# Second block's attention: head by head, or by pairs of heads, between the tiles of a projection

## The edit

The scores of a pair are issued as first product of both heads, then second product of both, after one wait. The transposes of a pair's weights (six) now stand together behind every even tile of zc from 12 to 26, and the sums over the values of a pair together behind every even tile from 14 to 28, ahead of the next pair's transposes. Their order within the pair is: first product of both heads, second product of both. No instruction of VectorE or ScalarE is changed.

```diff
--- before.py
+++ after.py
@@ -1145,18 +1145,20 @@
 
             project_split("zk", x2, 12, after_zk, ((x_lo, 6), (x_lo, 8)), two_pairs)
 
-            def scores(n):
-                i, b = n // 2, HD * (n % 2)
+            def scores(i):
                 kt = i // 4
-                if n == 0:
+                if i == 0:
                     pe.wait_ge(at["nrm"], 10)
                     pe.wait_ge(v_cp, 1)
-                if n >= 4:
-                    pe.wait_ge(at["sce"], n - 3)
-                bank = 4 + n % 4
-                mm(ps[:, bank, 0:P], qk[b:b + HD, 2 + i, 0:P], qk[b:b + HD, kt, 0:P], start=True, stop=True)
-                mm(ps[:, bank, P:3 * P], qk[b:b + HD, 2 + i, P:S], qk[b:b + HD, kt, :],
-                   start=True, stop=True).then_inc(at["sc"], 1)
+                if i >= 2:
+                    pe.wait_ge(at["sce"], 2 * i - 2)
+                for e in range(2):
+                    b, bank = HD * e, 4 + (2 * i + e) % 4
+                    mm(ps[:, bank, 0:P], qk[b:b + HD, 2 + i, 0:P], qk[b:b + HD, kt, 0:P], start=True, stop=True)
+                for e in range(2):
+                    b, bank = HD * e, 4 + (2 * i + e) % 4
+                    mm(ps[:, bank, P:3 * P], qk[b:b + HD, 2 + i, P:S], qk[b:b + HD, kt, :],
+                       start=True, stop=True).then_inc(at["sc"], 1)
 
             def after_zg(k):
                 if k == 0:
@@ -1168,38 +1170,41 @@
                                                     vfm[:, i, tt * P:(tt + 1) * P], ident)
                     m.then_inc(v_tr, 1)
                 if k >= 6:
-                    scores(2 * (k - 6))
-                    scores(2 * (k - 6) + 1)
+                    scores(k - 6)
 
             project_split("zg", x2, 8, after_zg)
 
-            def pv(n):
-                i, b = n // 2, HD * (n % 2)
-                kv = (2 * (i // 4) + n % 2) * HD
-                pe.wait_ge(at["tre"], n + 1)
-                if n % 2 == 0 and i >= 2:
+            def pv(i):
+                pe.wait_ge(at["tre"], 2 * i + 2)
+                if i >= 2:
                     pe.wait_ge(at["gs"], i - 1)
-                o = ps[b:b + HD, 6 + i % 2]
-                p = ptr[:, n % 2]
-                mm(o[:, 0:S], vtok[:, 0, kv:kv + HD], p[:, 0:2 * P], start=True, stop=False, skip_group_check=True)
-                mm(o[:, P:S], vtok[:, 1, kv:kv + HD], p[:, 2 * P:3 * P], start=False, stop=True,
-                   skip_group_check=True).then_inc(at["pv"], 1)
-
-            def after_zc(k):
-                if k < 6:
-                    scores(4 + 2 * k)
-                    scores(5 + 2 * k)
-                n = k - 12
-                if 0 <= n < QH:
-                    if n % 4 == 0:
-                        pe.wait_ge(at["pr"], n // 4 + 1)
-                    if n >= 2:
-                        pe.wait_ge(at["tre"], n - 1)
+                for e in range(2):
+                    kv = (2 * (i // 4) + e) * HD
+                    mm(ps[HD * e:HD * e + HD, 6 + i % 2, 0:S], vtok[:, 0, kv:kv + HD], ptr[:, e, 0:2 * P],
+                       start=True, stop=False, skip_group_check=True)
+                for e in range(2):
+                    kv = (2 * (i // 4) + e) * HD
+                    mm(ps[HD * e:HD * e + HD, 6 + i % 2, P:S], vtok[:, 1, kv:kv + HD], ptr[:, e, 2 * P:3 * P],
+                       start=False, stop=True, skip_group_check=True).then_inc(at["pv"], 1)
+
+            def turn_weights(i):
+                if i % 2 == 0:
+                    pe.wait_ge(at["pr"], i // 2 + 1)
+                if i:
+                    pe.wait_ge(at["tre"], 2 * i)
+                for n in range(2 * i, 2 * i + 2):
                     for e in range(3):
                         m = nc.tensor.transpose(ps[:, 4 + n % 2, e * P:(e + 1) * P], prob[:, n, e * P:(e + 1) * P], ident)
                     m.then_inc(at["tr"], 1)
-                if 1 <= n <= QH:
-                    pv(n - 1)
+
+            def after_zc(k):
+                if k < 6:
+                    scores(2 + k)
+                i = (k - 12) // 2
+                if k % 2 == 0 and 1 <= i <= QH // 2:
+                    pv(i - 1)
+                if k % 2 == 0 and 0 <= i < QH // 2:
+                    turn_weights(i)
 
             project_split("zc", x2, 32, after_zc)
```

## What the kernel has to compute

```python
h = rms_norm(x, norm_gain[i])
z = h @ w_in[i]
q, k, v, g_attn, c_b, c_c, c_h, g_conv = jnp.split(z, SPLITS, axis=-1)
q = partial_rope(rms_norm(q, q_norm_gain[i]), pos)
k = partial_rope(rms_norm(k, k_norm_gain[i]), pos)
y_attn = sliding_window_attention(q, k, v, attn_sinks[i]) * jax.nn.silu(g_attn)
y_conv = c_b * short_conv(c_c * c_h, conv_w[i]) * jax.nn.silu(g_conv)
x = x + jnp.concatenate([y_attn, y_conv], axis=-1) @ w_out[i]

def sliding_window_attention(q, k, v, sinks):
    ...
    scores = jnp.einsum('bnqhgd,bnkhd->bnhgqk', qb, kb, ...) * (HEAD_DIM ** -0.5)
    scores = jnp.where(mask[None, :, None, None], scores, NEG_INF)
    ...
    m = jnp.maximum(jnp.max(scores, axis=-1, keepdims=True), sink)
    e = jnp.exp(scores - m)
    probs = e / (jnp.sum(e, axis=-1, keepdims=True) + jnp.exp(sink - m))
    out = jnp.einsum('bnhgqk,bnkhd->bnqhgd', probs.astype(v.dtype), vb)
```

## The kernel as it stood

| What | Value |
|---|---|
| time, median of 3 runs | 1977.8 us (1977.33 to 1982.95) |
| profiled execution, span | 1978.9 us |
| mean granted TensorE clock | 0.991 |
| PE busy | 1935.3 us, 98% |
| PEld busy | 1677.4 us, 85% |
| DVE busy | 1434.4 us, 72% |
| ACT busy | 906.9 us, 46% |
| POOL busy | 122.5 us, 6% |
| DMA, mean over the span | 211 GB/s |
| chain that ended last: PE | 88% |

### Profiler output for the unedited kernel

One profiled execution on the slowest core, in us unless ns is written; L12 is line 12 of the kernel. 1 busy time (PEld: TensorE's weight loads), 2 busy tenths in 40 slices (PEclk: granted clock), 3 DMA queues, 4 the chain that ended last, 5 costly groups with the idle time before them and its releaser, 6 DMA issues.

```text
span 1978.9 us, 32865 instructions
## 1 busy us (share of the span) xinstructions
PE 1935.3 (98%) x12898; PEld 1677.4 (85%) x12898; DVE 1434.4 (72%) x2025; ACT 906.9 (46%) x1476; POOL 122.5 (6%) x126
## 2 busy tenths in 40 slices
PE   7999999999999989999999999999999999999998
PEld 5888888888888878888888888888888888888887
DVE  7897959434769988888877775444477967767876
ACT  3346221142344555555555554444465446545554
POOL 0000002000014300000000000000010000002200
PEclk8999999999999999999999999999999999999999
DMA  9996424664429846666555556555634545446553
GB/s 393 421 419 217 149 86 152 231 236 171 172 108 385 337 166 239 236 251 254 196 195 186 189 189 232 190 190 185 207 150 171 190 149 192 150 159 224 184 182 125
DMA packets 58936, 418.34 MB, mean 211 GB/s; under 512 B 6673, under 2 KB 7057, under 8 KB 12561
## 3 DMA queue, kind: packets, MB, share of 16 engines
q1 hardware_dynamic: 52210, 366.59, 50.2%
q0 software_dynamic: 6336, 46.14, 6.1%
q10 hardware_dynamic: 288, 4.19, 0.5%
HBM read 410.60 MB, written 6.29 MB: 211 GB/s over the span
## 4 chain that ended last, share of the span: by engine, by line
PE 88%; DVE 6%; DMA 3%; issue 2%; ACT 1%; POOL 1%; SPq 0%; DVEq 0%; ACTq 0%; POOLq 0%
PE ps L717 43%; PE ps L720 21%; PE ps L694 10%; PE ps L837 2%; DMA bk<-in_ada 2%; DVE ar L1917 1%; DMA zb<-in_ada 1%; PE ps L832 1%; PE ps L979 1%; PE ps L1109 1%; PE ps L853 1%; PE ps L968 1%; PE ps L878 1%; POOL h L601 0%; DVE bk L1724 0%
## 5 line engine op out<-in xcount | busy, mean ns | idle before, releaser
L717 PE MATMUL ps<-x_pair,whi 128*128 128x512 f32 x2464 | 793.4, 398 | 5.3 <-issue 2.8
L1746 DVE TENSOR_TENSOR wlo<-ring,whi 128x1024 fp32r<-128x1024 f32 x468 | 549.8, 1210 | 101.6 <-ACT whi L1266 97.5
L720 PEld LDWEIGHTS ps<-x_pair,wlo 128*128 128x128 f32 x2464 | 463.8, 188 | 95.6
L720 PE MATMUL ps<-x_pair,wlo 128*128 128x256 f32 x2464 | 511.4, 278 | 0.0
L1266 ACT ACTIVATE whi<-ring 128x1024 fp32r<-128x1024 f32 x468 | 462.4, 1031 | 97.4 <-PE ps L720 94.8
L717 PEld LDWEIGHTS ps<-x_pair,whi 128*128 128x128 f32 x2464 | 387.0, 189 | 26.7 <-issue 11.8
L1273 ACT ACTIVATE px<-ps 128x256 f32<-128x256 f32 x202 | 77.5, 384 | 448.4 <-PE ps L720 448.4
L717 PE MATMUL ps<-hid_pair,whi 128*128 128x512 f32 x688 | 216.8, 395 | 0.0
L720 PEld LDWEIGHTS ps<-hid_pair,wlo 128*128 128x128 f32 x688 | 129.3, 188 | 29.9
L694 PE MATMUL ps<-mixb,ring 128*128 128x256 f32 x640 | 142.4, 385 | 0.0
L694 PEld LDWEIGHTS ps<-mixb,ring 128*128 128x128 f32 x640 | 123.0, 193 | 17.3
(11 more groups left out here) (306 smaller groups left out, 2359.6 us busy)
## 6 DMA issues: line engine op xcount, KB each, us to landing
ring<-in_fi SPq DMA_DIRECT2D x86, 1024.0 KB, 4.8
ring<-in_zin SPq DMA_DIRECT2D x52, 1024.0 KB, 4.8
ring<-in_fo SPq DMA_DIRECT2D x32, 1024.0 KB, 4.9
ring<-in_ada SPq DMA_DIRECT2D x26, 1024.0 KB, 6.4
bk<-in_ada SPq DMA_DIRECT2D x22, 1024.0 KB, 18.0
ring<-in_wr SPq DMA_DIRECT2D x16, 1024.0 KB, 4.8
ring<-in_wv SPq DMA_DIRECT2D x16, 1024.0 KB, 4.9
ring<-in_wo SPq DMA_DIRECT2D x16, 1024.0 KB, 9.1
```

The costliest lines, as they stand in the source:

```text
L717: mm(ps[:, bank, 0:2 * S], whi[:, slot, j * P:(j + 1) * P], x2(k0 + j), start=first and j == 0, stop=False, skip_group_check=True)
L720: m = mm(ps[:, bank, 0:S], wlo[:, slot, j * P:(j + 1) * P], x2(k0 + j)[:, 0, :], start=False, stop=last and j == n - 1, skip_group_check=True)
L1746: V.tensor_tensor(wlo[:, hf % WB, 0:m], ring[:, u % RING, 1024 * x:1024 * x + m], whi[:, hf % WB, 0:m].bitcast(F32), ALU.subtract).then_in ...
```

## Timing with the edit

The edit hardly moved the run time (-0.4%).

The changed kernel takes 1970.99 us (median of 4 runs, 1968.84 to 1976.97), the kernel before 1980.07 us in the same comparison. The ratio is 0.996 with a 95% interval of 0.9944 to 0.9976: faster by 0.4%, about 8 us by the ratio and 9.1 us by the two medians. The forecast of 1970.9 us, in 1967.0 to 1975.5, held.

What follows compares the result with a forecast made beforehand. The prediction took TensorE, busy for 98% of the span, to set the time. Insertions of 19.3 us before and 12.7 us after gave 6.6 us saved, perhaps half a microsecond more: 1970.9 us, range 1967.0 to 1975.5.

Steps and rivals of the forecast that it cites:

- What attention gives up on TensorE comes off the end: Last input projection (zc): its tiles run without a gap, so time saved on score, transpose and value products shortens the kernel.
- Neighbouring column halves overlap: Value sums: a pair's two halves, a tile apart before, overlap as neighbours; a pair priced at 0.86 us.
- The scores' new order brings nothing: Scores of a pair: the row halves already overlap before the change, so the new order saves 0 us.
- No new wait: Copies of the transposed weights: they keep their tiles, so no new wait is expected.
- the way to slower that the forecast named: Eight tiles: bunching makes TensorE wait for ScalarE's copy, about 1 us each beyond the saving; 1985 us, chance of slower 0.03.
- The sum of 6.6 us: Transposes and value sums between zc's matmuls: insertions cost 19.3 us before and 12.7 us after, 6.6 us saved.
- Fewer switches may add half a microsecond: Returns from attention products to the zc projection: fewer of them may save half a microsecond more.

## Review

### Why the prediction was right, and where its sum was off

**Main cause.** The change saves 8.31 us of TensorE's time between the first transpose of the attention's weights and the output projection (127.13 us before, 118.82 us after), and TensorE sets the pace there, so the kernel's time falls by about as much, from 1980.07 to 1970.99 us. 5.27 us of it are overlap: the sums over the values of a pair's two heads use different column halves of TensorE, and as neighbours they run at once, 0.80 us for both. With both heads written to the same column half, and all else the same, the pair took 1.45 us, the stretch 124.09 us and the kernel 1977.28 us. The remaining 3.04 us go mostly with entering and leaving the 64-column shape 8 times instead of 16: with transposes put between a pair's two heads, each further visit cost 0.28 us beside the lost overlap. At that price 8 visits make 2.2 us; 0.8 us stay unplaced.

**"What attention gives up on TensorE comes off the end": right.** The profile of before had TensorE busy for 98% and no gap in these tiles. After, the stretch is 8.31 us shorter, and the profiled output projection starts 3.69 us earlier although that execution was 4.62 us behind when the stretch began; the spans differ by 3.7 us.

**"Neighbouring column halves overlap": right.** It was read from a place in the first block where 16 records of 128 columns stood within 1.02 us. The busy time of the sums fell from 16.4 to 8.3 us with their mean durations unchanged, and with both heads written to one column half the stretch took 5.27 us more. The Trainium skill, "TensorEngine Tiling (Array Packing)", Key Properties, says that different tiles of the array can load weights and multiply in parallel; the trace agrees, with 0.80 us for two heads against 1.45 us in one half.

**"The scores' new order brings nothing": right.** From the first score to the first transpose the kernels take 86.77 and 86.70 us. With both heads' scores in one row half the kernel of before took 91.72 us there, so the halves had overlapped all along, although its program was ordered head by head. It was the records of before that told this: both heads' first product stood ahead of any second product.

**"No new wait": right.** The weights' copies by ScalarE stay in the tiles where they were, and no wait of TensorE on ScalarE or VectorE is new in the stretch. The second copy of each pair ended at least 1.5 us before the pair's sums started (1679.82 against 1681.36 for the first pair), so the way to slower that the forecast named, TensorE waiting for that copy, did not come about.

**The sum of 6.6 us: too small by 1.7 us, and the time met partly by luck.** The forecast took an insertion to end where the projection restarts: 1.21 us for three transposes and one head's sums before, 19.3 us in total, and 1.6 us for six transposes and a pair's sums after, 12.7 us in total. But the first matmuls of the projection also run slower behind an insertion. Against the 5.57 us of a projection tile without attention, the insertion of before cost 6.90 - 5.57 = 1.33 us, and the total was 21.2 us, 1.9 us more than forecast. The same was left out for the kernel after, but there another error made up for it: the forecast charged a pair's sums with 0.86 us and another 0.1 us for the passage to the transposes, where 0.80 us held both, so the visit itself took 1.44 us (0.80 + 0.64). With the slower restart two tiles cost 12.75 - 11.15 = 1.60 us more than the bare projection, and the total was 12.9 us. The term that was mis-sized is therefore the insertion of before. "Fewer switches may add half a microsecond" pointed the right way and was short of it: the forecast allowed about 7 us in all, and 8.31 us were measured. The forecast time of 1970.9 us fell on the measured 1970.99 us all the same, since it was counted down from a median of 1977.8 us, where the later comparison had 1980.07; that closeness is luck.

**What did not matter.** The order within a pair: with the sums head by head, still as neighbours, the stretch took 118.86 us and the kernel 1972.19 us. The transposes together: with the transposes left one head a tile and only the sums in pairs it took 118.92 us and 1971.59 us. The rival reading, that 9 interruptions of the projection are cheaper than 17, falls with that run, which had 17 and kept all but 0.10 us.

### What to carry to other kernels

When two matmuls use different halves of TensorE's rows or columns, put them next to each other in its queue; the order inside such a group made no difference here (118.86 against 118.82 us). Look at start times first: if records of both halves already start together, a new order has nothing to give. And count how often the queue goes into a half-width shape and back, since each visit here cost about 0.3 us, while full-width work of another kind between the tiles, here the transposes, cost nothing more when it was spread over 16 tiles instead of 8 (0.10 us in the whole stretch). Last, price an inserted piece of work by the length of a tile with it and of one without it, not by the time up to the first matmul behind it: here the second way missed 0.12 us of each 1.33 us.

### What the runs showed of the hardware

TensorE does not keep to the program's order of starts between its halves. The kernel of before issues first and second product of one head and then those of the other, and the records have four of the first product and then four of the second, in 0.86 us for the pair; with both heads' scores computed in one row half, the same order of instructions gives two, two, two, two in 1.50 us. The same holds for column halves: head by head, the sums of a pair took the same 0.80 us as in alternation, while starts in program order would have added about 0.53 us a pair (an estimate from start-to-start times of 0.21 us for 256 columns and 0.11 us for 128). The Trainium skill, "TensorE: Matmul & The Clock Gate", The mechanism, says that matmuls start and end strictly in program order, without reordering, while weight loads are pulled ahead. These starts and these times do not fit that, and the measurement decides; of the ends nothing can be said, as they are modelled.

A change of shape has a price. Between full-width work and the 64-column sums the weight load stood idle at each of the 32 changes before and the 16 after, 0.17 us, or 0.13 us where the sums followed the projection directly. The matmuls on the two sides started 0.20 to 0.21 us apart, where neighbouring transposes start 0.11 us apart. One visit more between transposes, in and out again, cost 0.28 us. The Trainium skill, "TensorEngine Tiling (Array Packing)", Key Properties, says that changing the tiling mode, unlike changing the tile within it, drains TensorE. The trace agrees in that such idle time stands at every change of shape, while the weight loads of the two column halves start 0.01 us apart.
